# Retention steps in another order: rotary in two steps, normalised copies in halves, squares spread, gated rows later

**Profile.** One profiled execution on the slowest core, in us unless ns is written; L12 is line 12 of the kernel. 1 busy time (PEld: TensorE's weight loads), 2 busy tenths in 40 slices (PEclk: granted clock), 3 DMA queues, 4 the chain that ended last, 5 costly groups with the idle time before them and its releaser, 6 DMA issues.

```text
span 4271.5 us, 67887 instructions; the slowest of 8 cores (4237.5 to 4271.5 us)
## 1 busy us (share of the span) xinstructions
PE 3789.3 (89%) x19654; PEld 1726.8 (40%) x19654; DVE 2597.4 (61%) x3806; ACT 2147.1 (50%) x4122; POOL 255.9 (6%) x481
## 2 busy tenths in 40 slices
PE   5998677589999899997889889888896899999999
PEld 2443344234444344443334334344342344444444
DVE  2444377576666566663655656556553767777774
ACT  3554466465555455542433343343432766666653
POOL 1000300000000000001000000000010000000000
PEclk9999888799999999998999999999998899999999
DMA  6496634345657755446455645646553355555544
GB/s 147 98 153 112 202 86 113 104 151 187 209 177 205 210 191 190 160 167 224 158 174 171 208 156 179 197 154 205 182 168 110 130 178 195 195 185 191 193 160 159
DMA packets 275952, 719.03 MB, mean 168 GB/s; under 512 B 21712, under 2 KB 83408, under 8 KB 264528
## 3 DMA queue, kind: packets, MB, share of 16 engines
q1 hardware_dynamic: 253216, 600.10, 42.7%
q0 software_dynamic: 22384, 114.60, 11.7%
HBM read 699.18 MB, written 120.59 MB: 192 GB/s over the span
## 4 chain that ended last, share of the span: by engine, by line
PE 66%; DVE 12%; DMA 9%; issue 6%; ACT 4%; SPq 1%; DVEq 1%; POOL 1%; ACTq 0%; POOLq 0%
PE ps L782 25%; PE ps L762 13%; PE ps L1098 6%; PE ps L229 5%; PE ps L1089 3%; PE ps L1108 3%; PE ps L751 3%; DMA sb<-ffn_dn_b 2%; DMA abT<-sb 2%; DVE sb L1250 2%; DVE sb L1251 2%; PE ps L1145 1%; DVE sb L1288 1%; DVE sb L1299 1%; DMA x2T<-sb 1%
## 5 line engine op out<-in xcount | busy, mean ns | idle before, releaser
L782 PE MATMUL ps<-sb,sb 128*128 128x512 bf16 x5632 | 1259.3, 382 | 25.8 <-DVE sb L859 15.0
L872 DVE SCALAR_TENSOR_TENSOR sb<-sb,sb,sb 128x512 f32<-128x512 f32 x1408 | 986.0, 746 | 439.7 <-ACT sb L826 426.9
L782 PEld LDWEIGHTS ps<-sb,sb 128*128 128x128 bf16 x5632 | 552.4, 98 | 708.6 <-issue 55.3
L825 ACT ACTIVATE sb<-ps 128x512 f32<-128x512 f32 x704 | 420.0, 597 | 791.5 <-PE ps L782 790.8
L762 PE MATMUL ps<-sb,sb 128*128 128x512 bf16 x2816 | 635.9, 383 | 19.7 <-DMA sb<-ffn_dn_b 19.1
L1098 PE MATMUL ps<-sb,sb 128*128 128x512 bf16 x2048 | 487.5, 381 | 0.0
L826 ACT ACTIVATE sb<-ps,sb 128x512 f32<-128x512 f32 x704 | 482.9, 686 | 0.0
L762 PEld LDWEIGHTS ps<-sb,sb 128*128 128x128 bf16 x2816 | 277.3, 99 | 361.2 <-issue 37.1
L229 PE MATMUL ps<-sb,sb 128*128 128x512 bf16 x1280 | 296.6, 383 | 20.2 <-DVE sb L335 16.9
L1108 PE MATMUL ps<-sb,sb 128*128 128x512 bf16 x1024 | 254.2, 393 | 35.8 <-ACT sb L1181 16.0
L1098 PEld LDWEIGHTS ps<-sb,sb 128*128 128x128 bf16 x2048 | 193.7, 98 | 210.7 <-issue 9.1
(11 more groups left out here) (111 smaller groups left out, 3616.6 us busy)
## 6 DMA issues: line engine op xcount, KB each, us to landing
sb<-ffn_up_b SPq DMA_DIRECT2D x352, 512.0 KB, 4.4
sb<-ffn_dn_b SPq DMA_DIRECT2D x128, 704.0 KB, 6.4
sb<-r_wvg_b SPq DMA_DIRECT2D x64, 1024.0 KB, 9.5
sb<-xT SPq DMA_DIRECT2D x16, 2048.0 KB, 18.7
sb<-rope SPq DMA_DIRECT2D x64, 512.0 KB, 6.0
sb<-r_wqk_b SPq DMA_DIRECT2D x128, 256.0 KB, 4.9
sb<-r_wo SPq DMA_DIRECT2D x128, 256.0 KB, 3.7
ffn_up_b<-ffn_up_f POOLq DMA_DIRECT2D x44, 512.0 KB, 11.5
```

What stands on the lines that cost most here:

```text
L782: mm = e.matmul(pp[:], f.wub[n % 3][:, kc, half * 128:half * 128 + 128], f.xnb[t % 2][:, kc, :], start=kc == 0, stop=kc == 7)
L825: e.activation(out=ub[:, half, 2:NT + 2], in_=pp[:], func=AF.Copy).then_inc(f.au, 1)
L872: e.scalar_tensor_tensor(out=y[:, half, :], in0=ub[:, half, tap:tap + NT], scalar=k.ffn_cw[:, f.layer, ch, tap:tap + 1], in1=y[:, half, :] ...
```

**Old kernel.**

| what | before |
|---|---|
| median of 3 runs | 4275.83 us (4269.22 to 4491.46) |
| the profiled execution, its time / span of its slowest core | 4272.98 / 4271.5 us |
| spans of the 8 cores | 4237.5 to 4271.5 us |
| busy over the span: PE, DVE, ACT, POOL | 89%, 61%, 50%, 6% |
| one retention tile, 2455 to 2615 us: PE busy | 142.48 of 160 us |
| the same: DVE, ACT, POOL busy | 94.33, 63.20, 14.91 us |
| the same: one normalised copy on DVE (L1236), mean | 746 ns |
| the same: granted TensorE clock, DMA share | 0.96, 0.55 |
| share of the chain that ended last: PE, DVE, DMA, ACT | 66%, 12%, 9%, 4% |

**Computes.**

```python
def retention_mixer(xn, wq, wk, wv, wg, gn_gain, wo):   # S = 4096, D = 1024, 4 heads, dk = 256, dv = 512
    q, k = xn @ wq, (xn @ wk) * 256 ** -0.5             # per head
    v = xn @ wv
    o = chunkwise_retention(rotary(q, pos), rotary(k, pos), v)
    o = (o - mean(o)) * rsqrt(var(o) + EPS) * gn_gain
    return (silu(xn @ wg) * o) @ wo

def rotary(x, pos):
    ...
    return concatenate([x1 * cos - x2 * sin, x1 * sin + x2 * cos], axis=-1)

def step(state, qkv):                                   # one chunk of 128 positions
    scores = (qc @ kc.T) * inner_decay
    o = scores @ vc + (qc @ state) * q_decay
    state = state * chunk_decay + (kc * k_decay).T @ vc
```

**Patch.** The rotary step `rope` becomes `ra` (the two products, which read the PSUM pair) at the ends of slots 0 and 1, and `rc` (difference and sum, which write q and k) for q and k together at the end of slot 2, with two buffers for each product and a semaphore of its own. The eight normalised copies of a tile become two steps of four, inside slot 3 of the third and of the fourth unit. The four squares go to the slots of the second unit, with four buffers in place of two, and `norm` and `rs` to the end of slot 1 of the third unit. Step Y goes from the first part of a slot to behind E. The waits and loads follow the new semaphores.

```diff
@@ -940,7 +940,7 @@
 
 
     steps = [("x", 0), ("tab", 0), ("tab", 1)] + [("wqk", i) for i in range(4)] + [("wvg", 0), ("xr", 0), ("xr", 1)]
-    steps += [("sq", 0, p) for p in range(4)] + [("norm", 0), ("rs", 0), ("xn", 0)] + [("wo", n) for n in range(3)]
+    steps += [("sq", 0, p) for p in range(4)] + [("norm", 0), ("rs", 0), ("xn", 0, 0), ("xn", 0, 1)] + [("wo", n) for n in range(3)]
     for s in range(NUNIT + 3):
         proj, rec = s < NUNIT, 0 <= s - 1 < NUNIT
         half, oc = divmod(4 * s - 12, 8)
@@ -965,24 +965,28 @@
             if rec:
                 last = m + 1 == NCHUNK
                 steps.append(("B", m))
-                pieces[0] = ([] if last else [("C", m)]) + [("Y", m)]
+                pieces[0] = [] if last else [("C", m)]
                 pieces[1] = [] if last else [("T", m, 0), ("D", m), ("A", m + 1), ("T", m, 1)]
             elif s == 0 and j == 3:
                 pieces[1] = [("A", 0)]
+            if s % 4 in (2, 3) and j == 3 and s // 4 + 1 < NTILES:
+                pieces[1].append(("xn", s // 4 + 1, s % 4 - 2))
             if 1 <= m <= NCHUNK:
                 pieces[2] = [("E", m - 1)]
+            if rec:
+                pieces[2].append(("Y", m))
             for i in range(max(3, len(grp))):
                 if i < len(grp):
                     steps.append(grp[i])
                     if grp[i][0] == "w" and grp[i][1] + 3 < 8 * 2 * NTILES:
                         steps.append(("wo", grp[i][1] + 3))
                 steps += pieces[i] if i < 3 else []
-            if j < 2 and proj:
-                steps.append(("rope", 2 * s + j))
-            if s % 4 == 2 and s + 4 < NUNIT + 2 and s // 4 + 1 < NTILES:
-                t = s // 4 + 1
-                steps += {0: [("sq", t, 0), ("sq", t, 1)], 1: [("sq", t, 2), ("sq", t, 3)],
-                          2: [("norm", t), ("rs", t)], 3: [("xn", t)]}[j]
+            if proj:
+                steps += [[("ra", 2 * s)], [("ra", 2 * s + 1)], [("rc", 2 * s), ("rc", 2 * s + 1)], []][j]
+            if s % 4 == 1 and s // 4 + 1 < NTILES:
+                steps.append(("sq", s // 4 + 1, j))
+            if s % 4 == 2 and j == 1 and s // 4 + 1 < NTILES:
+                steps += [("norm", s // 4 + 1), ("rs", s // 4 + 1)]
     return steps
...
-    c.sqb = k.bufs(2, [128, 2, NT], BF16)
+    c.sqb = k.bufs(4, [128, 2, NT], BF16)
...
-    c.ra = k.buf([128, 2, NT], F32)
-    c.rb = k.buf([128, 2, NT], F32)
+    c.ra = k.bufs(2, [128, 2, NT], F32)
+    c.rb = k.bufs(2, [128, 2, NT], F32)
...
@@ -1170,9 +1174,9 @@
             n = 4 * t + p
             if p == 0:
                 e.wait_ge(c.x_ld, 16 * (t + 1))
-            if n >= 2:
-                e.wait_ge(c.ss, n - 1)
-            e.activation(out=c.sqb[p % 2][:], in_=c.xt[:, 2 * p:2 * p + 2, :], func=AF.Square).then_inc(c.sq, 1)
+            if t:
+                e.wait_ge(c.ss, n - 3)
+            e.activation(out=c.sqb[p][:], in_=c.xt[:, 2 * p:2 * p + 2, :], func=AF.Square).then_inc(c.sq, 1)
         elif kind == "rs":
             t = s[1]
             e.wait_ge(c.ss, 4 * t + 4)
@@ -1228,32 +1232,34 @@
     for s in c.order:
         kind = s[0]
         if kind == "xn":
-            t = s[1]
+            _, t, part = s
             e.wait_ge(c.rs, 2 * t + 2)
             if t >= 2:
                 e.wait_ge(c.pj, c.g_at["g", 4 * (t - 2) + 3, 3] + 1)
-            for i in range(8):
+            for i in range(4 * part, 4 * part + 4):
                 e.scalar_tensor_tensor(out=c.xnb[t % 2][:, i, :], in0=c.xt[:, i, :], scalar=k.gains[:, 1, i:i + 1],
                                        in1=c.rsb[:], op0=ALU.mult, op1=ALU.mult).then_inc(c.xn, 1)
-        elif kind == "rope":
+        elif kind == "ra":
             n = s[1]
             u, is_k = divmod(n, 2)
-            g = ("k", u, 1) if is_k else ("q", u, 1)
-            pair = k.psum[:, 2 * is_k:2 * is_k + 2, :]
-            tab, out = c.tab[n % 3], (c.kt if is_k else c.qt)[u % 2]
-            e.wait_ge(c.pj, c.g_at[g] + 1)
+            pair, tab = k.psum[:, 2 * is_k:2 * is_k + 2, :], c.tab[n % 3]
+            e.wait_ge(c.pj, c.g_at["k" if is_k else "q", u, 1] + 1)
             e.wait_ge(c.tab_ld[n % 3], 16 * (n // 3 + 1))
-            if n:
-                e.wait_ge(c.rp, 4 * n)
+            if n >= 2:
+                e.wait_ge(c.rq, 2 * (n - 1))
             cos = tab[:, 0, :].rearrange("p (o n) -> p o n", o=1).broadcast_to([128, 2, NT])
             sin = tab[:, 1, :].rearrange("p (o n) -> p o n", o=1).broadcast_to([128, 2, NT])
-            e.tensor_tensor(out=c.ra[:], in0=pair, in1=cos, op=ALU.mult).then_inc(c.rp, 1)
-            e.tensor_tensor(out=c.rb[:], in0=pair, in1=sin, op=ALU.mult).then_inc(c.rp, 1)
-            e.wait_ge(c.rp, 4 * n + 2)
+            e.tensor_tensor(out=c.ra[n % 2][:], in0=pair, in1=cos, op=ALU.mult).then_inc(c.rp, 1)
+            e.tensor_tensor(out=c.rb[n % 2][:], in0=pair, in1=sin, op=ALU.mult).then_inc(c.rp, 1)
+        elif kind == "rc":
+            n = s[1]
+            u, is_k = divmod(n, 2)
+            ra, rb, out = c.ra[n % 2], c.rb[n % 2], (c.kt if is_k else c.qt)[u % 2]
+            e.wait_ge(c.rp, 2 * n + 2)
             if u >= 2:
                 e.wait_ge(c.po, 4 * (u - 1))
-            e.tensor_tensor(out=out[:, 0, :], in0=c.ra[:, 0, :], in1=c.rb[:, 1, :], op=ALU.subtract).then_inc(c.rp, 1)
-            e.tensor_tensor(out=out[:, 1, :], in0=c.rb[:, 0, :], in1=c.ra[:, 1, :], op=ALU.add).then_inc(c.rp, 1)
+            e.tensor_tensor(out=out[:, 0, :], in0=ra[:, 0, :], in1=rb[:, 1, :], op=ALU.subtract).then_inc(c.rq, 1)
+            e.tensor_tensor(out=out[:, 1, :], in0=rb[:, 0, :], in1=ra[:, 1, :], op=ALU.add).then_inc(c.rq, 1)
         elif kind == "A":
             m = s[1]
             e.wait_ge(c.sc, m + 1)
...
-                e.wait_ge(c.rp, 4 * (n - 3) + 2)
+                e.wait_ge(c.rp, 2 * (n - 2))
```

More of the change, by code:

```diff
@@ L1026, in ret_setup @@
     c.sq, c.ss, c.rs, c.xn = k.sem("rt_squares"), k.sem("rt_square_sums"), k.sem("rt_rstd"), k.sem("rt_normed")
-    c.pj, c.rp, c.va, c.ga, c.wa = (k.sem("rt_" + n) for n in ("proj_done", "rotary", "v_copied", "gate", "added"))
+    c.pj, c.rp, c.rq, c.va, c.ga, c.wa = (k.sem("rt_" + n) for n in ("proj_done", "rotary_products", "rotary", "v_copied", "gate", "added"))
     c.sc, c.tr, c.dm, c.kc = (k.sem("rt_" + n) for n in ("scores", "k_transposed", "masked", "k_copied"))
@@ L1053, in ret_bank_free @@
     if p[0] in ("q", "k"):
-        e.wait_ge(c.rp, 4 * (2 * p[1] + (p[0] == "k")) + 2)
+        e.wait_ge(c.rp, 2 * (2 * p[1] + (p[0] == "k")) + 2)
     elif p[0] == "v":
@@ L1077, in ret_pe @@
                     e.wait_ge(c.sq, 4 * t + kc // 2 + 1)
-                mm = e.matmul(k.ps[7][:], k.ones[:], c.sqb[kc // 2 % 2][:, kc % 2, :], start=kc == 0, stop=kc == 7)
+                mm = e.matmul(k.ps[7][:], k.ones[:], c.sqb[kc // 2][:, kc % 2, :], start=kc == 0, stop=kc == 7)
                 if kc % 2:
@@ L1113, in ret_pe @@
             qt, kt = c.qt[u % 2], c.kt[u % 2]
-            e.wait_ge(c.rp, 8 * u + 8)
+            e.wait_ge(c.rq, 4 * u + 4)
             if m:
```

**Outcome.** Change in run time: -3.6%.

The changed kernel is faster: the ratio of its time to that of the kernel before is 0.9636, with a 95% interval of 0.9585 to 0.9688. It took 4125.5 and 4126.9 us, the kernel before 4269.2, 4275.8 and 4280.2 us; executions in which a die ran at a lower clock, whatever the kernel, are left out of these times.

The account below looks back on a forecast made before the run. TensorE was taken to set the pace of the retention stage: 4276 - 80 (wait for the state update) - 25 (waits at the sums of squares) - 10 (slower matmuls) = 4161 us, 4120 to 4220 for 8 in 10.

Parts of the forecast that it names:

- What bounds the kernel there: Retention stage, about 1,290 us: TensorE sets the pace, busy 142.5 us in one tile of 160 us, idle in few repeated waits.
- the rotary sums ahead of the state update: Slots 0 and 1: moving two sums of about 0.69 us each shortens VectorE's lag by 1.4 us, closing gaps of 0.98 us.
- 80 us from that wait: Second state product waiting for VectorE's first state update, 91.4 us, 72 times: 80 us of it goes.
- 25 us from the waits around the sums of squares: TensorE's waits at the sums of squares, 36 us without the first: 25 us go; logarithm and table load keep about 1.5 us.
- 10 us from slower matmuls: Eight matmuls after the logarithm's stall took 3.57 instead of 1.89 us; up to 1.7 us saved seven times, 10 us taken.
- The other side, 90 us slower: Four sums hold up slot 3 and the next unit's scores by 2.8 us in 32 units: 4366 us; slower had chance 0.03.
- A rival by which the clock follows the idle share as a whole: Retention stage, rotary whole again: two thirds of 35 us of slower matmuls return, about 4215 us, clock 0.98; no chance given.
- The theory that the rotary's gaps cost little: Retention stage, rotary whole again: 60 to 65 us of waits return, clock stays near 0.99, up to 15 us for longer gaps.
- the 20 to 24 us that it foretold for the squares: Squares and sums as before: half clock after the waits at the sums, 3.4 us each, another 20 to 24 us.

**Why the prediction was right, and where its size was off.**

The forecast was 4161 us and faster by over 2%, with a range of 4120 to 4220; measured were about 4126 us against 4276, in the range and in the direction, and 35 us faster than the likeliest case. The main cause of the gain: VectorE no longer does two rotary sums ahead of the state update that TensorE waits for. This alone, done on the kernel before, shortened the retention stage by 72 of the 138 us.

**What bounds the kernel there: right.** The prediction took TensorE to set the pace of the retention stage, so that its idle time could be won, 160 of 1319 us. (It called the stage about 1,290 us long; its sum does not use this length.) A stage with the same matmuls became 138 us shorter (median of the cores, 1318.7 to 1180.6 us), while VectorE was busy 781 us before and after.

**The main cause, the rotary sums ahead of the state update: right.** The prediction said that VectorE came late out of a whole rotary into slots 1 and 2, that two sums less would shorten its lag behind TensorE's output product by 1.4 us, and that this would close nearly all the gaps there, of which it named one of 0.98 us. On the slowest core there were 60, 66 us in sum, 10 of them 1.7 us long. In one of these the lag fell by 1.46 us and TensorE's wait from 1.71 to 0.24 us, by 1.47 us; the gaps of about 1 us closed. With the two rotary steps whole again the stage was 70 us longer; with the split as the only change to the old kernel it was 72 us shorter, half of the whole gain. The buffers of the products had stayed doubled when the steps were whole again, so the order did it, and not more buffers. The Trainium skill, Perfetto Trace Analysis, section Optimization Strategy, says that a gap that repeats on the engine that should be saturated can mean too few buffers: the squares below bear that out in this case, and the rotary, with a gap of the same look, does not. Of the 70 to 72 us, 60 to 64 us are idle time of TensorE, nearly all of it the second state product waiting for VectorE's update of the first half of the state (91.4 to 28.5 us when the split was done alone).

**80 us from that wait: right.** It fell by 82 us, from 91.4 to 9.3 us. 59 us came back with the whole rotary and 19 us with the normalised copies in one piece, where a single gap of 2.67 to 3.02 us stood in each of seven tiles. Whether halving the copies or moving them inside the slot closed it was not told apart.

**25 us from the waits around the sums of squares: right.** 24 us of idle time came back when squares and sums were put back with two square buffers. The cause named, that ScalarE with two buffers stands behind the sums and gets late with everything else, held as well: with four buffers at the old place the stage took 1177 us instead of 1217. The prediction left 1.5 us in each of seven tiles for logarithm and table load; measured were 1.83 us in five tiles and 2.11 us in one. It named the earlier unit beside the buffers; with four buffers the earlier place brought nothing. The Trainium skill, ScalarE: Activation LUTs, section What ACT_TABLE_LOAD costs, gives about 1283 ns for the load and about 2.66 us with the drain of the engine. The traces agree on the load and not on the drain. ScalarE and then TensorE in one tile of the changed kernel (start, duration, line, idle before):

```profile
2461.98 1.28 ACT L1185 ACT_TABLE_LOAD   x1 [1.06 <-PE ps L1082]
2463.28 0.69 ACT L1185 ACTIVATE sb<-ps,sb 128x512 f32<-128x512 f32 x1
```

```profile
2464.32 1.89 PE L1112 MATMUL ps<-sb,sb 128*128 128x512 bf16 x8 [1.83 <-ACT sb L1185]
```

The load takes 1.28 us and the 0.69 us logarithm starts 0.02 us after it. In seven of the eight tiles of the kernel before, the load itself started 0.02 us behind an activation that had just ended. The measurement decides here: load and logarithm are 1.99 us, and TensorE goes on 0.35 us after them.

**10 us from slower matmuls: mis-sized, 33 us measured.** The prediction counted only the slow group after the logarithm, 1.7 us in seven tiles, and took a part of it. TensorE's busy time in the stage fell by 33 us for the same matmuls (1158.7 to 1126.1 us). So this one term makes 23 of the 35 us that the kernel was faster than forecast. The idle time makes 1 to 2 us (105 forecast, 106.4 measured); some 10 us lie outside the length of the stage, 5 of them in how early the slowest core reached it, and no run assigns them. The step that failed is that only the longest stall was taken to cost clock. Four consecutive windows of the kernel before show the stretch around the sums (start and end, length, busy us of PE, PEld, DVE, ACT and POOL with their instructions, the granted clock, DMA share and GB/s; a granted clock of 1 is 2.4 GHz, 0.5 is 1.2 GHz):

```profile
2520.00:2534.00 14.00, 12.64 (x69) 5.98 (x70) 8.87 (x16) 2.46 (x4) 0.74 (x2) 1.00 0.73 263
2534.00:2543.00 9.00, 3.42 (x14) 0.94 (x12) 1.63 (x3) 7.78 (x12) 0.74 (x2) 0.89 0.01 2
2543.00:2550.00 7.00, 6.96 (x25) 2.83 (x26) 1.68 (x3) 1.55 (x4) 0.00 (x0) 0.65 0.12 37
2550.00:2562.00 12.00, 9.43 (x47) 4.22 (x45) 8.99 (x16) 4.46 (x8) 2.09 (x4) 0.98 0.53 182
```

TensorE is busy for 3.42 of 9 us, and in the 7 us after that its mean granted clock is 0.65, a mix of 1.2 and 2.4 GHz. The slow stretch outlives the stall. Such stretches lay not only at the stalls of the sums: the record of the granted clock of core 5 has 15 at 1.2 GHz behind the start of the stage, 75 us in sum, 7 at the sums, 2 at the gap behind the copies in one piece, 4 at a rotary gap of 1.7 us and 2 among the last chunks. Six of the ten gaps of 1.7 us and five of the seven behind the copies had none; with the copies in one piece put back into the changed kernel, six of the seven had one (core 1). The changed kernel has 3 on core 3, 10 us. Half of the difference, (75 - 10) / 2 = 32 us, is nearly the 35 us by which the busy time of these two cores differs. The Trainium skill, TensorE: Matmul & The Clock Gate, section HAM oscillation — how this bites in real kernels, counts the cost of a throttled stretch as its length times (1 - 1.2/2.4); these traces agree within 3 us, with 32 us by that count and 35 us measured.

Where the clock part came from was tested too. Undoing the rotary brought back 60 us of idle time and 9 of slower matmuls; the squares, 24 and 13; the copies, 17 and 9. A microsecond of waiting at the sums or the copies cost about three times as much in slower matmuls (0.5 us) as one at the rotary (0.15 us). A rival by which the clock follows the idle share as a whole foretold 23 us with the rotary and missed. The theory that the rotary's gaps cost little was right, but the 20 to 24 us that it foretold for the squares were 13. Why a given stall is followed by a slow stretch and its equal in the next tile is not, these runs leave open.

**The other side, 90 us slower because the four sums hold up slot 3 and the next unit's scores: did not happen.** No wait of TensorE's scores for q and k appears after the change, and nothing was lost by putting all four sums together.

**Gated rows at the end of the slot: no part in it.** The prediction gave this part nothing, and with the scaling of the gated rows back early in the slot the stage took 1178.7 us against 1180.6. ScalarE then waited 266 us for GpSimd in the stage, and no wait of TensorE grew by as much as 1 us for it.

The three parts that count, undone one at a time, bring back 70 + 36 + 26 = 132 of 138 us; the rest is not assigned to a part.

**What to carry to other kernels.**

Where an engine that serves TensorE works its list in order, look for work that is not due yet and stands ahead of work that is: here two additions of 0.69 us, not needed for one or two slots, held up a state update some sixty times. In the slot looked at closely the wait shrank one for one with the lag, and where it was shorter than the time saved it closed. A gap that repeats can come from the order or from too few buffers, so undo the one while the other is kept before crediting either. Count a stall of some 2.7 us, or several shorter ones that lie close together, twice, as waiting and as slower matmuls around them: here they gave back another half of their length, while gaps of 1 to 1.7 us spread over the stage gave back 0.15 of it.

**What the runs showed of the hardware.**

- Granted clock at short stalls. In the retention stage of the kernel before, no wait of TensorE was longer than 2.9 us, and yet the clock fell to 1.2 GHz around four waits of 0.86, 0.35, 1.54 and 2.86 us that lay together, and in some tiles at a single one of 1.7 or 2.67 us. In the changed kernel (core 3) it stayed at 2.4 GHz in the five tiles where the wait for the logarithm was 1.83 us, and fell once around this wait, in the tile where it was 2.11 us.
- VectorE began its next instruction before the last one's record ended (1.21 us operations started 1.13 us apart), but a sum that read the product just written waited 0.17 us for it. With the sums at the end of slot 2 that wait is gone as well.
- With the gated rows early again, the spans of the eight cores of one execution lay 149 us apart (4110.6 to 4260.0 us), and their lengths of this stage 2 us (1178 to 1180 us). The time had been lost before and behind the stage, so the stage was a sharper measure than the kernel's time.
